# GLU projected first, q and k left un-normalised, router logits of one tile as column tiles

**Profile.** One profiled execution on the slowest core, in us unless ns is written; L12 is line 12 of the kernel. 1 busy time (PEld: TensorE's weight loads), 2 busy tenths in 40 slices (PEclk: granted clock), 3 DMA queues, 4 the chain that ended last, 5 costly groups with the idle time before them and its releaser, 6 DMA issues.

```text
span 1240.6 us, 14139 instructions
## 1 busy us (share of the span) xinstructions
PE 1208.3 (97%) x5876; PEld 571.2 (46%) x5876; DVE 394.6 (32%) x925; ACT 161.0 (13%) x301; POOL 7.6 (1%) x27
## 2 busy tenths in 40 slices
PE   8999999999999999999999999999999999999997
PEld 6787888875533333333333333333333333333332
DVE  3485788242523121112221112312111122221112
ACT  2232100310111100010101001110000101001002
POOL 2000000000000000000000000000000000000000
PEclk9999988999999999999999999999999999999999
DMA  6322121189899999999999999999999999999996
GB/s 190 136 103 102 69 69 68 69 317 422 324 409 426 429 428 426 427 428 427 427 429 425 427 430 427 427 427 428 428 425 429 426 428 428 426 427 429 426 427 252
DMA packets 45777, 436.39 MB, mean 352 GB/s; under 512 B 6137, under 2 KB 6490, under 8 KB 20842
## 3 DMA queue, kind: packets, MB, share of 16 engines
q1 hardware_dynamic: 45570, 435.31, 84.2%
q10 hardware_dynamic: 136, 0.10, 0.1%
HBM read 434.35 MB, written 1.05 MB: 351 GB/s over the span
## 4 chain that ended last, share of the span: by engine, by line
PE 82%; DMA 12%; DVE 3%; ACT 1%; SPq 1%; issue 0%; DVEq 0%; ACTq 0%
PE psum L786 77%; DMA ring<-in_w_gate_up 12%; PE psum L1146 2%; PE psum L1115 1%; SPq L408 1%; PE psum L1121 1%; DVE ring L1542 1%; DMA acc<-in_x 0%; PE psum L807 0%; DVE ring L1403 0%; ACT ring L556 0%; DVE acc L1741 0%; DVE ring L1399 0%; PE psum L1053 0%; PE psum L843 0%
## 5 line engine op out<-in xcount | busy, mean ns | idle before, releaser
L786 PE MATMUL psum<-ring 128*64 128x512 f32 (+8 forms) x4872 | 1042.2, 524 | 20.4 <-DMA ring<-in_w_gate_up 9.6
L786 PEld LDWEIGHTS psum<-ring 128*64 128x64 f32 (+5 forms) x4872 | 469.6, 155 | 544.5 <-issue 483.7
L1678 DVE COPY ring<-psum 128x512 f32<-128x512 f32 x33 | 22.8, 691 | 508.4 <-PE psum L786 508.4
L705 ACT ACTIVATE ring<-psum 128x512 f32<-128x512 f32 x33 | 19.7, 598 | 384.5 <-PE psum L786 384.5
L1673 DVE TENSOR_TENSOR ring<-psum,gain 128x512 f32<-128x512 f32 x32 | 22.1, 692 | 144.3 <-PE psum L1115 144.3
L786 PE MATMUL psum<-acc,early 128*64 128x512 f32 x256 | 62.0, 605 | 0.0
L728 ACT ACTIVATE ring<-psum 128x512 f32<-128x512 f32 x33 | 19.7, 597 | 242.9 <-PE psum L786 242.9
L1471 DVE SCALAR_TENSOR_TENSOR ring<-ring,early 128x256 f32<-128x256 f32 x120 | 50.1, 478 | 0.8
L1686 DVE TENSOR_TENSOR ring<-psum,tabE 128x512 f32<-128x512 f32 x60 | 38.6, 686 | 28.4 <-PE psum L1146 28.4
L1146 PEld LDWEIGHTS psum<-ident,ring 128*128 128x128 f32 x264 | 28.3, 141 | 24.5 <-issue 24.5
L724 ACT ACTIVATE ring<-ring 128x512 f32<-128x512 f32 x32 | 20.2, 632 | 141.4 <-DVE ring L1689 141.4
(11 more groups left out here) (229 smaller groups left out, 404.1 us busy)
## 6 DMA issues: line engine op xcount, KB each, us to landing
ring<-in_w_gate_up SPq DMA_DIRECT2D x127, 2048.0 KB, 31.6
ring<-in_w_down SPq DMA_DIRECT2D x63, 2048.0 KB, 31.1
ring<-in_w_in SPq DMA_DIRECT2D x6, 2048.0 KB, 8.2
ring<-in_w_merge SPq DMA_DIRECT2D x4, 2048.0 KB, 8.1
ring<-in_w_out SPq DMA_DIRECT2D x2, 2048.0 KB, 13.9
ring<-in_w_conv_out SPq DMA_DIRECT2D x1, 2048.0 KB, 7.8
ring<-in_w_dn_out SPq DMA_DIRECT2D x1, 2048.0 KB, 8.2
ring<-in_w_gate_up SPq DMA_DIRECT2D x2, 1024.0 KB, 44.0
```

The costliest lines, as they stand in the source:

```text
L705: nc.scalar.activation(gu_s[:, 0:512].rearrange("p (four c) -> p four c", c=P), pb[0].rearrange("p (c four) -> p four c", c=P), ACT.Copy). ...
L786: return nc.tensor.matmul(o, l, r, start=a, stop=z, **kw)
L1678: V.tensor_copy(gu_s[:, 512:1024].rearrange("p (four c) -> p four c", c=P), pb[1].rearrange("p (c four) -> p four c", c=P)).then_inc(S["ev ...
```

**Timings so far.**

| what | value |
|---|---|
| time, median of 2 runs | 1244.98 us (1244.95 to 1245.01) |
| the profiled execution's own time | 1242.32 us |
| its span | 1240.6 us |
| granted TensorE clock over the span | 0.992 |
| TensorE (PE) busy | 1208.3 us (97%) |
| VectorE (DVE) busy | 394.6 us (32%) |
| ScalarE (ACT) busy | 161.0 us (13%) |
| moved from HBM | 434.35 MB, 351 GB/s over the span |
| DMA share in the first 260 us | 0.1 to 0.9 |
| DMA share from 350 us on | about 1.0, at 427 GB/s |

**Computes.**

```python
hn = rms_norm(h, norm_mix_g)
q_p, k_p, v_p, a_p, b_p, go_p, glu_p = split(hn @ w_in)     # w_in: 1024 x 3592
qkv = silu(causal_depthwise_conv(concat(q_p, k_p, v_p), conv_qkv_w))   # 4 taps
q = l2_norm(q) * 128 ** -0.5;  k = l2_norm(k)
beta = sigmoid(b_p);  g = -exp(a_log) * softplus(a_p + dt_bias)
o = rms_norm(chunked_gated_delta_rule(q, k, v, g, beta), dn_norm_g) * silu(go_p)
#   inside: solve (I + strict_tril(beta k k^T * gamma)) against v*beta and k*beta*exp(g_cum)
u = (glu_p + b_glu);  u = u[:, :512] * sigmoid(u[:, 512:])
u = silu(layer_norm(causal_depthwise_conv(u, conv_dw_w) + conv_dw_b))  # 31 taps
gates = sigmoid(hn @ w_merge + b_merge)
h = h + (gates[:, :1024] * (o @ w_dn_out) + gates[:, 1024:] * (u @ w_conv_out + b_conv_out)) @ w_out
hn2 = rms_norm(h);  logits = hn2 @ w_router + b_router       # top 4 of 32 experts
h = h + moe(hn2, logits)                                      # w_gate_up 8 MB, w_down 4 MB an expert
```

**Change tried.** The new order of the projections is GLU gate, GLU value, k, q, v, output gate, merge gates. `x` comes in two halves and is transposed raw; the row factors of the first RMSNorm are spread by three matmuls with diagonal matrices and multiplied in as `hnT` is copied out of PSUM, and the first projection takes `hnT` step by step. q and k are no longer divided by their norms: the squared norm of k goes into the per-token factor `bt`, that of q into the gated norm of the output. The alpha and beta columns are projected as four column tiles, the weights stationary, and so are the router's logits of the first token tile. In the inverse, TensorE takes single projection steps between the heads (`fill_one`), waits for each unit by itself, and VectorE takes the short convolutions of v and single taps of the wide convolution between the units. The LayerNorm of branch B comes behind the delta rule. The core of the diff:

```diff
             if g < 6:
-                c0 = [0, HW_, 2 * HW_, 3 * HW_ + 2 * H + HW_ + 512, 3 * HW_ + 2 * H + HW_, 3 * HW_ + 2 * H][g]
+                c0 = [3 * HW_ + 2 * H + HW_ + 512, 3 * HW_ + 2 * H + HW_, HW_, 0, 2 * HW_, 3 * HW_ + 2 * H][g]
...
-            for g in range(2):
-                src, dst = mix_group(g)
-                sp.dma_start(dst, src).then_inc(s_mixw[g % 2], 16)
+            src, dst = mix_group(0)
+            sp.dma_start(dst[:, 0:4, :], src[:, 0:4, :]).then_inc(s_w0, 16)
+            sp.dma_start(dst[:, 4:KT, :], src[:, 4:KT, :]).then_inc(s_mixw[0], 16)
+            src, dst = mix_group(1)
+            sp.dma_start(dst, src).then_inc(s_mixw[1], 16)
...
-            sc.wait_ge(s_x, 16)
-            for t in range(NT):
-                nc.scalar.activation(xn[:, t, :], acc[:, t, :], ACT.Square, accum_out=st[:, t:t + 1]).then_inc(s_ss, 1)
...
+            nc.scalar.activation(st[:, 4:7], st[:, 0:3], ACT.Sqrt, bias=eps[:, 0:1], scale=1.0 / D).then_inc(s_rt, 1)
+            sc.wait_ge(s_ht, 2)
+            nc.scalar.activation(rbc[:, 0:META + P], pb[0][:, SEQ:SEQ + META + P], ACT.Copy).then_inc(s_rt, 1)
...
-            keep_warm(7, 2 * P, 7)
-            pe.wait_ge(s_cols, 2)
-            for k in range(KT):
-                if k == 0:
-                    pe.wait_ge(s_xn, 3)
-                for n, c0 in UNITS:
-                    src = xmn[0:META, k * P:(k + 1) * P] if n == META else xn[:, (c0 - META) // P, k * P:(k + 1) * P]
-                    last = nc.tensor.transpose(pb[k][:, c0:c0 + n], src, ident[0:n, 0:n])
-                last.then_inc(s_ht, 1)
-            pe.wait_ge(s_ha, KT // 2)
-            pe.wait_ge(s_hv, KT // 2)
...
+            pe.wait_ge(s_meta, 16)
+            turn_x(META, 0, xm[0:META, :], True)
+            pe.wait_ge(s_x, 16)
+            turn_x(P, META, acc[:, 0, :], False)
+            mm(pb[7][:, 288:416], ones, ones)
+            pe.wait_ge(s_x1, 16)
+            turn_x(P, META + P, acc[:, 1, :], False).then_inc(s_ht, 1)
+            for _ in range(6):
+                mm(pb[7][:, 288:416], ones, ones)
+            pe.wait_ge(s_ss, 5)
+            mm(pb[0][:, SEQ:SEQ + META], ones[0:META, :], dg[0:META, 0:META])
+            mm(pb[0][:, SEQ + META:SEQ + META + P], ones, dg[:, META:META + P]).then_inc(s_ht, 1)
+            mm(pb[1][:, SEQ:SEQ + P], ones, dg[:, META + P:SEQ]).then_inc(s_ht, 1)
...
+            nxt, step_k = [0], [0]
+
+            def fill_one(until=N_PROJ):
+
+                i, k = nxt[0], step_k[0]
...
+                last = mm(pb[i % PROJ_BANKS][:, 0:SEQ - c0], w[:, k, (i % 4) * P:(i % 4 + 1) * P], hnT[:, k, c0:SEQ], k == 0, k == KT - 1)
+                if k == KT - 1:
+                    last.then_inc(s_proj, 1)
+                    nxt[0] += 1
+                step_k[0] = (k + 1) % KT
...
-            def l2_sum(i):
-                if i >= 4:
-                    pe.wait_ge(s_l2r, i - 3)
-                mm(pb[3 + i % 4][:, 0:SEQ], ones[:, :], tmpB[:, i % H, :]).then_inc(s_l2, 1)
...
-                    last = mm(pb[7][0:n, 2 * H * u:2 * H * (u + 1)], hnT[:, k, c0:c0 + n], wab[:, k, :], k == 0, k == KT - 1)
...
+            for k in range(KT):
+                j = k % 4
+                last = mm(pb[6][32 * j:32 * (j + 1), 0:SEQ], wab[:, k, :], hnT[:, k, :], k < 4, k >= 4)
+            last.then_inc(s_abm, 1)
...
-                    last = mm(heads(3 + u, n)[:, h, :], gbc[0:n, u, h, :], tri[0:n, 0:n])
-                last.then_inc(s_gr, 1)
+                last = mm(pb[6][0:n, SEQ + 2 * H * u:SEQ + 2 * H * (u + 1)], part_sums[:, c0:c0 + n], pick[:, 0:2 * H])
...
-                    last = mm(beta_rows(u)[:, h, :], bbc[0:n, u, h, :], ident[0:n, 0:n])
...
+                mm(pb[6][0:n, SEQ + 32 + H * u:SEQ + 32 + H * (u + 1)], tri[0:n, 0:n], tok_s[0:n, 10, u, :])
+            for u, (n, c0) in enumerate(UNITS):
+                mm(heads(3 + u, n), ones[0:n, :], trig[0:n, u, :, 0:n]).then_inc(s_gr, 1)
...
+            pe.wait_ge(s_silu, 1)
...
+                for h in range(H):
+                    last = nc.tensor.transpose(heads(3 + u, P, n)[:, h, :], qkv[:, K0 + h, c0:c0 + n], ident[:, :])
+                last.then_inc(s_kt, 1)
+            for u in (1, 2, 0):
+                n, c0 = UNITS[u]
+                if u == 0:
+                    pe.wait_ge(s_kc, 2)
+                for h in range(H):
+                    last = mm(heads(LB[u], n, n)[:, h, :], qkv[:, K0 + h, c0:c0 + n], qkv[:, K0 + h, c0:c0 + n])
+                last.then_inc(s_at, 1)
+            project_up_to(VP0)
+
...
-                    last = mm(heads(3 + u, n, n)[:, h, :], qkv[:, K0 + h, c0:c0 + n], kbT[:, h, c0:c0 + n])
-                last.then_inc(s_at, 1)
-            for u in (1, 2):
-                n, c0 = UNITS[u]
-                for h in range(H):
-                    last = mm(heads(5 + u)[:, h, :], qkv[:, K0 + h, c0:c0 + n], qkv[:, Q0 + h, c0:c0 + n])
-                last.then_inc(s_at, 1)
-            project(GO0 + 3)
...
+            pe.wait_ge(s_atv, 3)
             nx = 0
+            solved_at = {u: u + 1 for u in range(3)}
             solved = 3
...
-                pe.wait_ge(s_lyv, solved)
                 for u in lvl_units[l]:
                     n, _ = UNITS[u]
+                    pe.wait_ge(s_lyv, solved_at[u])
                     for h in range(H):
-                        last = mm(small_at(u, "x")[:, h, 0:n // 2], aT[0:n, u, h, 0:n], half(inv[0:n, u, h, 0:n], l, 0))
+                        last = mm(small_at(u, "x")[:, h, :], aT[0:n, u, h, 0:n], half(inv[0:n, u, h, 0:n], l, 0))
+                        if h == 1 and u > 0:
+                            fill_one()
                     last.then_inc(s_lx, 1)
-                fill(1)
+                    fill_one()
                 for u in lvl_units[l]:
                     n, _ = UNITS[u]
                     nx += 1
                     pe.wait_ge(s_lxv, nx)
-
                     if l > 0 and 4 << l <= n:
                         for h in range(H):
-                            mm(small_at(u, "y")[:, h, 0:n // 2], invT[0:n, u, h, 0:n], half(xlv[0:n, u, h, 0:n], l, 0))
+                            mm(small_at(u, "y")[:, h, :], invT[0:n, u, h, 0:n], half(xlv[0:n, u, h, 0:n], l, 0))
+                            if h == 3 or h == 1 and u > 0:
+                                fill_one()
                     for h in range(H):
-                        last = mm(small_at(u, "yt")[:, h, 0:n // 2], xlv[0:n, u, h, 0:n], half(invT[0:n, u, h, 0:n], l, 1))
+                        last = mm(small_at(u, "yt")[:, h, :], xlv[0:n, u, h, 0:n], half(invT[0:n, u, h, 0:n], l, 1))
+                        if h == 1 and u > 0:
+                            fill_one()
                     last.then_inc(s_ly, 1)
-                solved += len(lvl_units[l])
-                if l % 2 == 0:
-                    fill(1)
-            fill(N_PROJ)
+                    fill_one()
+                    solved += 1
+                    solved_at[u] = solved
...
-            pe.wait_ge(s_uc, CT)
-            for c in range(CT):
-                last = mm(pb[5][:, 0:TOK], ones[:, :], ucT[:, c, :], c == 0, c == CT - 1)
-            last.then_inc(s_lm, 1)
-            fill(1, N_PROJ)
...
             new_values(1)
...
+            project_up_to(MG0 + 6)
+            output(1)
+            for h in range(H):
+                last = mm(heads(4)[:, h, :], kD[:, 1, h, :], vn[:, h, :])
+            last.then_inc(s_su, 1)
+            project_up_to(MG0 + 7)
+            pe.wait_ge(s_sv, H)
+            new_values(2)
+            head_squares(1)
+            project_up_to(MG0 + 8)
+            output(2)
+            project_up_to(MG0 + 9)
+            head_squares(2)
+            project_up_to(MG0 + 10)
+
+            pe.wait_ge(s_uc, CT)
+            for c in range(CT):
+                last = mm(pb[7][:, 0:TOK], ones[:, :], ucT[:, c, :], c == 0, c == CT - 1)
+            last.then_inc(s_lm, 1)
+            project_up_to(MG0 + 11)
             pe.wait_ge(s_lsq, 1)
...
+            project_up_to(N_PROJ)
...
+            def first_parts():
+                pe.wait_ge(s_wr, 32)
+                pe.wait_ge(s_hv, KT + 3)
+                for k in range(KT):
+                    j = k % 4
+                    last = mm(pb[2][E * j:E * (j + 1), 0:P], wr[:, k, :], hn2T[0, k // 4][:, k % 4, :], k < 4, k >= 4)
+                last.then_inc(s_lg, 1)
+
             def first_logits():
-                pe.wait_ge(s_wr, 32)
-                pe.wait_ge(s_hv, KT // 2 + 3)
-                logits(0, range(KT))
+                pe.wait_ge(s_pd, 2)
+                mm(pb[2][:, P:P + E], logit_parts, pick).then_inc(s_lg, 1)
 
             out_tile(0, 0)
             out_tile(1, 0, {2: lambda: turn_router(0, range(4))})
...
...
+            v.wait_ge(s_x1, 16)
+            V.tensor_tensor_reduce(out=xn[:, 1, :], in0=acc[:, 1, :], in1=acc[:, 1, :], scale=1.0, scalar=0.0,
```

(109 more changed lines are left out.)

596 lines of the change are left out of this document (287 added, 309 removed).

**Estimate beforehand.** TensorE was taken to bound the kernel from the first projection to the mixer's end. Savings of 7, 4.1, 6, 5 and 3 to 4 us were summed to 26 us, giving 1219 us, range 1206 to 1238 us.

**Outcome.** The kernel now needs 2.6% less time.

| | kernel before | kernel after |
|---|---|---|
| time, median | 1244.98 us (2 runs) | 1213.14 us (1213.03 to 1213.25, 2 runs) |
| ratio to before | 1 | 0.9742, 95% interval [0.9713, 0.977] |
| profiled execution: time, span | 1242.32, 1240.6 us | 1213.03, 1211.3 us |
| granted clock over the span | 0.992 | 0.997 |
| TensorE busy | 1208.3 us | 1186.0 us |

A forecast was written before the change was run, and what follows sets the result against it.

The forecast's parts named there:

- The start: Before the first projection: raw transposes and work pipelined behind x's second half start it near 10.5 instead of 17.5 us, saving 7 us.
- The sums of squares: Among the projections: the matmuls for sums of squares of q and k fall away, saving 4.1 us.
- The alpha and beta columns, the gate and beta rows and the router's tile: Small matmuls before the experts: column tiles and three wide matmuls replace them, estimated at 6 us with the router's tile.
- The waits: TensorE's idle time of 2.6, 1.5 and 1.4 us in three stretches is mostly filled by single projection steps: 5 us.
- The clock: Granted clock of 0.88 and 0.87 over two stretches costs 6.7 us; denser work in the inverse may return 3 to 4 us.
- The inverse: The triangular inverse begins some 30 us earlier, so merge projections cover its tail instead of it standing at the end.
- The strongest way to the other side: In the inverse, busy in-order VectorE makes TensorE wait 2 us per half-level: 28 us and more lost, kernel ending at 1250 us.

**Why the prediction was right, and where it was off.**

The prediction was 1219 us, in a range of 1206 to 1238 us, at 0.53 for faster by over 2%; measured were 1213.14 us, 0.9742 of before with an interval of [0.9713, 0.977]. The main cause is the one that it named: TensorE bounds the kernel up to the experts, and what it saves there comes off the end. Both traces reach the first transposes of the expert stage 29.6 us apart (350.7 and 321.1 us) and need the same 890 us from there, as do seven of the eight traces of variants and of the kernel after run again (889.5 to 890.5 us, with those transposes at 319.4 to 340.6 us); the eighth, with the old start, needs 893.3. That it is TensorE's arrival, and not the earlier stream of weights, is shown by an execution of a variant (matmuls the size of the removed sums and rows put back) in which the experts' first loads were issued 6.4 us later than in the kernel after, and TensorE then lost 6.9 us in the router to a clock of 0.50: the transposes and the end came 12 us later, with the DMA share down to 0.27 while the stream waited for TensorE's releases. Issuing the first two loads 12.6 us later changed nothing (1213.14 us), but left the DMA engines busy with other weights, so it shows little. The saving of 31.8 us was forecast as 26. Run again beside the kernel before on another chip, the kernel after took 1213.92 against 1241.89 us, a ratio of 0.9791 [0.9771, 0.9812], so the gain was 28.0 us there. Point by point:

- The start, forecast at 7 us (first projection at 10.5 instead of 17.5 us): it is 5.7 us, at 11.8 us. TensorE waited another 1.0 us for the first copy of the transposed, normalised input, which came behind the last copy of the spread row factors. With the old start alone the expert stage's first transposes came 5.1 us later; the kernel took 1222.7 us in the median against 1213.92 us, of which 4.7 us are left when each execution's time is multiplied by its mean clock.
- The sums of squares, 4.1 us, are gone as forecast. The alpha and beta columns, the gate and beta rows and the router's tile were put at 6 us together; the matmul work that left the stretch is 11.5 us, so these and smaller pieces are worth 7.4. The mis-sized part of this term is the column tiles: eight matmuls of 272 columns added 1.1 us of busy time, and eight of 128 columns 0.6 us. Undoing the column tiles alone cost 5.6 us. Matmuls the size of the removed sums and rows, 7.3 us by the durations in the kernel before, added 5.7 us of busy time and cost 5.8 us when put back. In the four column tiles a record (half a float32 matmul) takes 0.07 us of busy time, a full-width one of the same length 0.25 us. The Trainium skill, "TensorE: Matmul & The Clock Gate", part 3 on packing small matmuls, states that matmuls of 32 output columns placed on different column groups run concurrently, and gives 2.38 times for three of them at 512 columns. The trace agrees.
- The waits, forecast at 5 us: 5.6 us, by TensorE's idle time between the first projection and those transposes, 10.84 us before and 5.27 us after.
- The clock, forecast to give back half of 6.7 us: this is the step that failed most by size. Its 6.7 us left out a third fall, at 210 us, outside the two stretches that it was read from. The five windows of 5 us below full clock had cost 8.5 us in the trace before, the two in the trace after cost 1.7, so 6.8 us came back. Over all executions the mean clock was 0.9918 before (25 executions, 10.2 us of the span) and 0.9963 after (7, 4.5 us), 5.7 us. The forecast gave "denser work in the inverse" as the reason, and the runs bear it out in part. With the same projection steps bunched but behind every half level of the inverse, the kernel took 1216.95 us, and by time times clock 0.6 us more than the kernel after. With none behind the second halves of levels 1, 3 and 5, as before, it took 1220.64 us against 1213.92 us beside it: TensorE waited 1.2 and 2.1 us for VectorE at the ends of levels 3 and 5, and the clock was 0.74 and 0.58 in the two windows of 5 us at the longer wait. The intervals of these two just touch, so the 6.7 us are likely rather than sharp; 2.5 of them are left at equal clock. That the waits cause the falls is not shown: in the trace of the kernel after, the clock also fell once, at 29.5 us, with no idle time of TensorE ahead of it for 17 us.
- The inverse, forecast to begin some 30 us earlier: VectorE's updates of the transposed inverse ran from 138.9 to 217.0 us before and from 91.3 to 165.3 us after, 48 us earlier. Its tail was already covered by projections before; what the new order took away at the end of the mixer is the 2.7 us that TensorE had waited there for VectorE behind the root of the gated norm.
- The strongest way to the other side, VectorE holding TensorE up in each half level for 28 us and more, did not happen: 1.7 us of waiting in the whole inverse. VectorE was busy for 74.1 of 86 us there (70.4 of 87 before), but its wide-convolution taps come one to ten at a time between the units, and the results that TensorE needs come in front of them.

With the old start, bunched steps, no column tiles and the sums' size put back, the kernel took 1231.92 us. The remaining 12.7 us to the kernel before are carried by the new order of the work. The placement of the projection steps has some 4 of them at most, the 1220.64 us with bare half levels less the 1216.95 us with bunched steps, which that variant already has. How the rest divides between the fewer waits before the inverse and at the end of the mixer, the later LayerNorm and the clock was not tried apart.

**What to carry to other kernels.**

When one engine bounds a stage and the next stage runs at a fixed rate, find one instruction that both traces have at the border and compare up to it: here it turned a change of a hundred places into four sums. Put independent work of the bounding engine behind every step that it hands to another engine, not leaving some of them bare; cutting it finely was not shown to matter. And where times of one kernel spread by several us, compare variants at equal clock before giving a part its price. Take small projections with the small weights stationary and side by side in column tiles: their cost is a fraction of that of full-width matmuls.

**What the runs showed of the hardware.**

Waits of TensorE of 1 us are enough to stand right ahead of a fall of its clock: in the kernel before each of three waits of 1.0 us, at 154, 181.5 and 207 us, was followed by windows of 5 us at 0.52 to 0.80 of the full 2.4 GHz, that is with part of the time at the lower level, 1.2 GHz. The Trainium skill, "TensorE: Matmul & The Clock Gate", section "A second HAM failure mode: psum-queue depth-cycling", tells of a bf16 kernel in which frequent short idle times between groups of matmuls made the clock go back and forth. The trace of the kernel before agrees for its three waits, 27 and 26 us apart.

Such a fall does not come each time. Three waits in the kernel after (0.9 us at 97 us, 0.8 us at 165 us, 1.3 us at 297 us in the router) had none behind them, while the same wait of 1.3 us had one right behind it with the old start and with the steps placed as before. Nor does it need a wait of this length. In the kernel after the clock fell to 0.50 at 29.5 us, for 3.4 us, when TensorE had just done sixteen 32x32 transposes and had not been idle since 11.8 us. In two variants (the sums' size put back, the column tiles undone) it lay at 0.50 for some 14 us from 299 us on, in the router, with no idle time over 0.3 us in the 10 us ahead of it; that cost 6.9 us, and the two traces of the kernel after have nothing there. Over the executions of one and the same kernel the time moves with it: 1210.6 us at a mean clock of 0.999 and 1218.7 us at 0.992. Differences of a few us between variants should be read beside their clocks.
